# Hybrid decoder layer: output projections five slots behind their tile instead of one

### Which function is being tuned?

```python
h = rms_norm(x, norm_w)
rq, rk, rv, rg, sq, sk, sv, sg = split(h @ w_in)          # 256 256 512 512 512 128 128 512 columns
ro = retention(rotary(rq), rotary(rk), rv)                # 4 heads, chunks of 128, recurrent state
ro = group_norm(ro) * ret_norm_w * silu(rg)
so = sliding_window_attention(rms_norm(sq), rms_norm(sk), sv, sinks, rel_bias)   # window 128, 8 heads
so = so * silu(sg)
out = x + concatenate([ro, so]) @ w_out
```

### What does the change do?

The output projection of tile u is done in slot u + 5 instead of u + 1 (LAG = 5): none in slots 0 to 4, one in slots 5 to 11, two in each of slots 12, 13 and 14, and those of tiles 13, 14 and 15 after slot 15. mT gets six buffers; the four new ones lie in the landing slots st[2] and st[3] of the weights. The lower half of the output weights is no longer loaded before the loop, but one piece in each of slots 0 to 3, and rounded there, one piece per slot; its upper half comes in two transfers, in slots 0 and 1. The second load of x and the stores move with the projections. The filler matmuls are gone. Left out of the diff are the same edits in sister functions (turn_swa, proj_sg, the waits of the score matmuls) and the ScalarE line that names the last mT buffer.

```diff
--- before.py
+++ after.py
@@ -29,6 +29,8 @@
 ACT_X = 5
 
 TAIL = NT - LEAD
+LAG = 5
+NMT = 6
 NXS = 4
 NXR = 3
 NXT = 7
@@ -44,7 +46,7 @@
 W_OUT = [(1, c0, 512, c, 2) for c0 in (0, 512) for c in (0, 2)]
 PIECES = W_FRONT + W_GATES + W_OUT
 N_FRONT = len(W_FRONT)
-LATE_SLOTS = (0, 1, 2, 3, 4, 5, 6, 9, 0, 1, 2, 3)
+LATE_SLOTS = (0, 1, 2, 3, 4, 5, 6, 9, 0, 1, 0, 1)
 
 
 def piece_slot(n):
@@ -114,6 +116,23 @@
 def n_weighed(t):
 
     return n_scores(t) if t <= TAIL else n_scores(TAIL) + 3 * (t - TAIL)
+
+
+def outs_of(t):
+
+    if t < LAG:
+        return []
+    if t < TAIL:
+        return [t - LAG]
+    return [2 * t - 17, 2 * t - 16]
+
+
+assert [u for t in range(NT) for u in outs_of(t)] == list(range(NT - 1))
+
+
+def out_slot(u):
+
+    return [t for t in range(NT) if u in outs_of(t)][0]
 
 
 def build_nc():
@@ -184,8 +203,11 @@
         Pff = sb("Pff", [128, 1024])
         Pbf = [sb(f"Pbf{i}", [128, 512], BF16) for i in range(4)]
         den = [sb(f"den{i}", [128, 16]) for i in range(2)]
-        mT = [sb(f"mT{i}", [128, 8, 128], BF16) for i in range(2)]
-        mT_f32 = [m[:, :, :].rearrange("p c n -> p (c n)").bitcast(F32) for m in mT]
+        mT = [sb(f"mT{i}", [128, 8, 128], BF16)[:, :, :] for i in range(2)]
+        mT_f32 = [m.rearrange("p c n -> p (c n)").bitcast(F32) for m in mT]
+        for i in (2, 3):
+            both = st[i][:, :].bitcast(BF16).rearrange("p (a c n) -> p a c n", a=2, c=8)
+            mT += [both[:, 0, :, :], both[:, 1, :, :]]
 
         rot_a, rot_b = [t1[:, :], mT_f32[0]], [t2[:, :], mT_f32[1]]
         sq_q, sq_k = [sqj[:, 0:512], mT_f32[0]], [sqj[:, 512:640], mT_f32[1][:, 0:128]]
@@ -248,10 +270,10 @@
         def b_pv(t):
             return L_PV if t >= TAIL else B_PV
 
-        def b_out(t):
-            if t + 1 == NT:
+        def b_out(u):
+            if u == NT - 2:
                 return L_END
-            return L_O if t + 1 >= TAIL else B_O
+            return L_O if u >= TAIL - LAG else B_O
 
         def p_buffer(t, which, g):
 
...
             def turn_ret(t):
                 sp.wait_ge(g_mr, t + 1)
-                if t > 1:
-                    sp.wait_ge(p_o, 2 * t - 2)
-                sp.dma_start_transpose(out=mT[t % 2][:, 0:4, :], in_=mixed[:, 0:512]).then_inc(d_mTr, 16)
+                if t >= NMT:
+                    sp.wait_ge(p_o, 2 * (t - NMT) + 2)
+                sp.dma_start_transpose(out=mT[t % NMT][:, 0:4, :], in_=mixed[:, 0:512]).then_inc(d_mTr, 16)
 
...
@@ -436,11 +458,9 @@
             load_rot(4)
             load_w(0, C_SG)
             turn_x(LEAD + 1)
-            load_w(1, 0)
             load_x(6)
-            load_w(1, 512)
-            load_xr(0)
             load_rot(5)
+            w_out = pieces_of(1, 0) + pieces_of(1, 512)
             for t in range(NT):
                 f = t + LEAD
                 if 0 < t <= TAIL:
@@ -449,22 +469,35 @@
                     load_x(t + 7)
                 if t + 6 < NT:
                     load_rot(t + 6)
-                if t + 1 < NT:
-                    load_xr(t + 1)
+                if LAG - 2 <= t < TAIL:
+                    load_xr(t - LAG + 2)
+                if TAIL <= t < NT - 1:
+                    load_xr(2 * t - 15)
                 if f < NT:
                     turn_qk(f)
                 if f + 2 < NT:
                     turn_x(f + 2)
+                if t < 4:
+                    load_piece(w_out[t])
                 if TAIL <= t < NT - 1:
+                    store(outs_of(t)[0], 0)
+                    store(outs_of(t)[0], 1)
                     turn_swa(t)
-                if t > 0:
-                    store(t - 1, 0)
+                if LAG <= t < NT - 1:
+                    store(outs_of(t)[-1], 0)
                 if t < NT - 1:
                     turn_ret(t)
                 if f < NT:
                     turn_qn(f)
-                if t > 0:
-                    store(t - 1, 1)
+                if LAG <= t < NT - 1:
+                    store(outs_of(t)[-1], 1)
+                if TAIL <= t < NT - 1:
+                    load_xr(2 * t - 14)
+            load_xr(NT - 1)
+            store(NT - 3, 0)
+            store(NT - 3, 1)
+            store(NT - 2, 0)
+            store(NT - 2, 1)
             store(NT - 1, 0)
             store(NT - 1, 1)
             for i in range(2 * NXR):
...
@@ -543,7 +571,7 @@
                 if 0 < t <= TAIL:
                     pe.wait_ge(a_gr, t)
                 if t > TAIL:
-                    pe.wait_ge(v_ot, 2 * t - 3)
+                    pe.wait_ge(v_ot, 2 * outs_of(t - 1)[1] + 1)
                 project(t, B_RG, C_RG, 512, p_rg)
 
             def proj_sg(t):
...
@@ -663,8 +691,8 @@
                     if g == 1 and t == 0:
                         pe.wait_ge(v_kn, 2 * LEAD)
                         pe.wait_ge(a_vx, LEAD)
-                    if g == 1 and 0 < t < TAIL:
-                        pe.wait_ge(v_ot, 2 * t - 1)
+                    if g == 1 and LAG <= t < TAIL:
+                        pe.wait_ge(v_ot, 2 * (t - LAG) + 1)
                     out = b_pv(t)[g][:, 0:260].rearrange("p (h e) -> p h e", h=4)
                     for hg in range(4):
...
@@ -685,37 +713,43 @@
                     ins = pe.transpose(T_M[half][:, c * 128:(c + 1) * 128], mixed[:, lo:lo + 128], ident[:, :])
                 ins.then_inc(p_tm, 1)
 
-            ALL, UPPER, LOWER = range(8), range(4, 8), range(4)
-
-            def out_part(t, hf, chunks):
-
-                first, last_one = chunks in (ALL, UPPER), chunks in (ALL, LOWER)
-                if first and hf == 0 and t + 1 < TAIL:
-                    pe.wait_ge(a_p, n_scores(t + 2))
-                if first and hf == 1 and t + 1 < TAIL:
-                    pe.wait_ge(v_sT, 2 * t + 4)
-                if first and hf == 0 and TAIL <= t + 1 < NT:
-                    pe.wait_ge(a_gr, t + 2)
-                if first and hf == 1 and TAIL <= t + 1 < NT:
-                    pe.wait_ge(a_gs, t + 2)
-                for c in chunks:
-                    if t == 0 and c < 4:
+            def out_part(u, hf):
+
+                if u < TAIL - LAG and hf == 0:
+                    pe.wait_ge(a_p, n_scores(out_slot(u) + 1))
+                if u < TAIL - LAG and hf == 1:
+                    pe.wait_ge(v_sT, 2 * out_slot(u) + 2)
+                if TAIL - LAG <= u < NT - 2:
+                    t = out_slot(u)
+                    if u == outs_of(t)[0] and hf == 0:
+                        pe.wait_ge(a_gr, t + 1)
+                    if u == outs_of(t)[0] and hf == 1:
+                        pe.wait_ge(a_gs, t + 1)
+                    if u == outs_of(t)[1]:
+                        pe.wait_ge(v_ot, 2 * (u - 1) + hf + 1)
+                if u == NT - 2:
+                    pe.wait_ge(v_sT, 2 * NT)
+                if u == NT - 1:
+                    pe.wait_ge(v_ot, 2 * (NT - 3) + hf + 1)
+                for c in range(8):
+                    if u == 0 and c < 4:
                         last = [m for m in pieces_of(1, hf * 512) if PIECES[m][3] <= c][-1]
                         wait_cast(pe, last, c - PIECES[last][3])
-                    if t == 0 and c == 4:
+                    if u == 0 and c == 4:
                         pe.wait_ge(dwo[hf], 16)
-                    if t + 1 < NT and c == 0:
-                        pe.wait_ge(d_mTr, 16 * (t + 1))
-                    if t + 1 < NT and c == 4:
-                        pe.wait_ge(d_mTs, 16 * (t + 1))
-                    if t + 1 == NT and c == 4:
-                        pe.wait_ge(a_mT, 1)
-                    if t + 1 == NT and c == 0:
+                    if u + 1 < NT and c == 0:
+                        pe.wait_ge(d_mTr, 16 * (u + 1))
+                    if u + 1 < NT and c == 4:
+                        pe.wait_ge(d_mTs, 16 * (u + 1))
+                    if u + 1 == NT and c == 0:
                         pe.wait_ge(a_mT, 2)
-                    ins = pe.matmul(b_out(t)[hf][:, :], mT[t % 2][:, c, :], w_out_bf[:, c, hf * 512:(hf + 1) * 512],
-                                    start=first and c == chunks[0], stop=last_one and c == chunks[-1])
-                if last_one:
-                    ins.then_inc(p_o, 1)
+                    ins = pe.matmul(b_out(u)[hf][:, :], mT[u % NMT][:, c, :], w_out_bf[:, c, hf * 512:(hf + 1) * 512],
+                                    start=c == 0, stop=c == 7)
+                ins.then_inc(p_o, 1)
+
+            def output(u):
+                out_part(u, 0)
+                out_part(u, 1)
 
 
             pe.wait_ge(v_oh, 1)
@@ -771,9 +805,8 @@
                 ret_out(t)
                 proj_skv(f)
                 proj_sg(t)
-                if t > 0:
-                    out_part(t - 1, 0, ALL)
-                    out_part(t - 1, 1, ALL)
+                for u in outs_of(t):
+                    output(u)
                 attend(t)
             scores_cur(TAIL)
             for t in range(TAIL, NT):
@@ -784,21 +817,18 @@
                     ret_state(t)
```

(91 more changed lines are left out.)

### What did one profiled run look like?

The page is one execution under the profiler, slowest core; times in us unless marked ns, Lnnn a source line. Parts: engine busy times, 40 slices in busy tenths (PEclk is TensorE's granted clock), DMA queues, the critical chain, the costliest instruction groups (busy, mean ns, idle before and its releaser), DMA issues.

```text
span 295.2 us, 7105 instructions; the slowest of 8 cores (291.2 to 295.2 us)
## 1 busy us (share of the span) xinstructions
PE 265.2 (90%) x1742; PEld 130.3 (44%) x1742; DVE 183.9 (62%) x551; ACT 195.1 (66%) x380; POOL 171.3 (58%) x191
## 2 busy tenths in 40 slices
PE   0788889964699999999999999999999999899995
PEld 0633455431154545454454535354545454344352
DVE  1526895353297484748483948485757567768681
ACT  3972668629345768586777768585865659787651
POOL 2037834855483847575757575756665567646730
PEclk9999999997769999999999999999999999999999
DMA  6999999999989958767795958595535443353413
GB/s 172 294 314 322 310 299 322 230 264 230 263 150 284 214 142 186 167 173 190 158 206 148 215 122 232 102 229 130 165 80 143 115 105 98 113 162 117 128 53 144
DMA packets 62983, 55.30 MB, mean 187 GB/s; under 512 B 44288, under 2 KB 46432, under 8 KB 62944
## 3 DMA queue, kind: packets, MB, share of 16 engines
q1 hardware_dynamic: 61888, 53.80, 69.9%
q0 software_dynamic: 1056, 1.05, 2.4%
HBM read 37.14 MB, written 8.39 MB: 154 GB/s over the span
## 4 chain that ended last, share of the span: by engine, by line
PE 67%; DMA 11%; SPq 8%; issue 5%; DVE 4%; POOL 2%; ACT 2%; DVEq 0%; ACTq 0%; POOLq 0%
PE p_b L490 38%; PE p_b L715 18%; DMA s_rt<-rope 11%; SPq L372 4%; PE p_b L584 3%; SPq L388 2%; PE p_b L670 1%; PE p_b L673 1%; POOL s_Pbf L1312 1%; PE p_b L620 1%; PE p_b L652 1%; PE p_b L648 1%; SPq L347 1%; PE p_b L634 1%; DVE s_Pbf L1101 1%
## 5 line engine op out<-in xcount | busy, mean ns | idle before, releaser
L490 PE MATMUL p_b<-s_w_in_bf,s_xT 128*128 128x512 bf16 (+1 forms) x680 | 149.7, 368 | 6.4 <-DVE s_t L1042 2.8
L490 PEld LDWEIGHTS p_b<-s_w_in_bf,s_xT 128*128 128x128 bf16 x680 | 62.8, 99 | 68.5 <-issue 17.8
L715 PE MATMUL p_b<-s_w_out_bf,s_mT 128*128 128x512 bf16 x256 | 57.9, 379 | 0.1
L1312 POOL TENSOR_TENSOR s_Pbf<-s_Pff,s_EBc 128x512 bf16<-128x512 f32 x32 | 39.9, 1267 | 22.7 <-ACT s_Pff L912 22.6
L1321 POOL TENSOR_TENSOR s_mixed<-s_ys,s_gates 128x512 bf16<-128x512 f32 x16 | 20.3, 1269 | 41.5 <-ACT s_gates L890 40.0
L912 ACT ACTIVATE s_Pff<-p_b,s_mtmp 128x512 f32<-128x512 f32 x54 | 35.4, 685 | 11.2 <-POOL s_Pbf L1312 10.7
L715 PEld LDWEIGHTS p_b<-s_w_out_bf,s_mT 128*128 128x128 bf16 x256 | 24.7, 98 | 30.0 <-issue 0.9
L1080 DVE TENSOR_TENSOR s_sT<-p_b,s_par 128x256 bf16<-128x256 f32 x32 | 12.1, 419 | 29.7 <-PE p_b L620 29.7
L1154 DVE TENSOR_TENSOR s_xr<-p_b,s_xr 128x512 f32<-128x512 f32 x32 | 22.0, 689 | 11.2 <-PE p_b L715 10.6
L912 ACT ACT_TABLE_LOAD x11 | 14.1, 1283 | 21.8 <-PE p_b L584 21.8
L1312 POOL TENSOR_TENSOR s_Pbf<-s_Pff,s_EBp 128x512 bf16<-128x512 f32 x22 | 27.8, 1287 | 0.0
(11 more groups left out here) (118 smaller groups left out, 385.7 us busy)
## 6 DMA issues: line engine op xcount, KB each, us to landing
s_xs<-x SPq DMA_DIRECT2D x16, 512.0 KB, 5.1
s_xr<-x SPq DMA_DIRECT2D x16, 512.0 KB, 5.1
out<-s_xr SPq DMA_DIRECT2D x32, 256.0 KB, 2.3
s_st<-w_in SPq DMA_DIRECT2D x8, 512.0 KB, 14.4
s_rt<-rope SPq DMA_DIRECT2D x16, 256.0 KB, 5.6
s_xr<-w_in SPq DMA_DIRECT2D x6, 512.0 KB, 14.1
s_w_out_bf<-w_in SPq DMA_DIRECT2D x4, 512.0 KB, 13.3
s_st<-w_out SPq DMA_DIRECT2D x4, 512.0 KB, 11.0
```

The source lines that it names most:

```text
L490: ins = pe.matmul(out[:, 0:n], xT[t % NXT][:, c, :], w_in_bf[:, c, c0:c0 + n], start=c == 0, stop=c == 7)
L715: ins = pe.matmul(b_out(t)[hf][:, :], mT[t % 2][:, c, :], w_out_bf[:, c, hf * 512:(hf + 1) * 512], start=first and c == chunks[0], stop=la ...
L1312: pool.tensor_tensor(Pbf[2 * g + which][:, :], p_buffer(t, which, g), EB[:, g * 4:(g + 1) * 4, :].rearrange("p h i -> p (h i)"), ALU.mult) ...
```

### How fast was the old version?

| | |
|---|---|
| median of 3 runs | 297.63 us (lowest 296.12) |
| the profiled execution, span of its slowest core | 295.2 us |
| TensorE busy | 265.2 us, 90% |
| ScalarE, VectorE, GpSimd busy | 195.1, 183.9, 171.3 us |
| 16 DMA engines, busy share of the whole span | 73% (queues 69.9 + 2.4 + 0.4 + 0.3) |
| TensorE's granted clock, all of the span but slices 10 to 12 of 40 | 0.9 or more of full speed |
| the same in slices 10 to 12 | 0.7, 0.7, 0.6 |
| chain that ended last, by line | projections L490 38%, output projection L715 18%, rope table's transfer 11% |

### What happened to the run time?

The edit cost 3.8% of the run time.

The changed kernel takes 308.05 us (median of 4 runs, 306.31 to 309.59) against 297.47 us of the kernel before beside it: ratio 1.0376, 95% interval 1.0329 to 1.0424. It is slower by about 11 us. One of the four runs of the kernel before fell into a slower state of the chip (328.57 us), and all ratios here are of fast runs alone. The profiled execution spans 306.2 us (before 295.2).

A forecast was written before the change was run, and what follows sets the result against it. The prediction took TensorE to bound the kernel. Early idle, clock, idle in emptied slots, filled tail waits and dropped fillers summed as 297.6 - 6.7 - 4.5 + 5.6 - 1.5 - 1.7 = 288.8 us, range 284.0 to 295.5.

The forecast's parts named there:

- Slots without output projection: Slots 1 to 4: each loses 3.5 us of output matmuls but takes about 13.2 us, not 11.8; together +5.6 us.
- The early stall: TensorE, mostly between 60 and 85 us: idle falls from 9.2 us to 2.5 (-6.7), slowed matmuls give 4.5 back.
- two late transfers: Between 60 and 85 us: tile 6 of x and tile 5's rope table, behind output weights, hold up TensorE.
- The clock: Matmuls slowed between 60 and 85 us (mean granted clock 0.76), a little more after 85: 4.5 us back.
- The tail: End of the run: the moved projections cost the same there, but fill waits, about -1.5 us; fillers go, -1.7.
- filled waits and dropped fillers: In the tail: projections fill TensorE's waits, about -1.5 us, and the eight filler matmuls go, -1.7 us.
- The strongest way to a slower kernel: Slots 1 to 4 stay 15.3 us, 14.0 us only added to tail, stall moves: about 305 us; slower 0.06.

### Why was the prediction wrong?

The forecast was 288.8 us, 8.8 us less than before; measured were 308.05, about 11 us more than before. The change does each output projection five slots behind its tile, so it takes some 14 us of output matmuls out of slots 1 to 4 and puts them at the end, where TensorE has work throughout and they made the tail 11.2 us longer. Two things kept this from paying, and both are measured. The main cause of the loss: the output weights were rounded in the same slot that issued their load, and the waits for them cost 11 us, the whole loss; with only the rounding put one slot later the kernel took 1.0009 of the time before. The main cause that no gain was left even then: the slots that lost the matmuls did not get shorter by them, since rings of dependences of about 14.5 us stood hidden under the full slot of 15.3 us.

Below, a slot's attention step is the place where TensorE multiplies the exponentials with v. The times between these steps tell how long a slot is.

- **Slots without output projection were forecast at 13.2 us. This was the failing step, and the largest miss.** It took one idle time, the 2.10 us in which ScalarE waits for the scores in a full slot of 15.3 us, for all the room that a slot has, and so counted 2.1 us saved in each. From the attention step of slot 1 to that of slot 5 the forecast meant three times 2.1 us less than the 61.1 us before; measured were 68.0, a miss of 13.2 us. Of these, 5.6 us are waits for output weights: with the rounding a slot later it was 62.4 us. The other 7.6 us are the slots themselves. The ring that the forecast overlooked: previous scores, two projections, retention, its statistics, group norm and gates on ScalarE, two products on GpSimd, attention result on VectorE, and back. In the kernel before, 1.22 us of GpSimd work added to this ring made every full slot 0.39 us longer and the kernel 1.9% slower, although GpSimd had 3.4 us of idle right before it and TensorE showed no wait from 92 to 244 us. So the spare room of the ring was about 0.83 us, and by this ring a slot could fall only to about 14.5 us. A second ring, from the retention over the normalised result and the q/k scaling to the next q/k projection, is as long: about 14.25 us, an estimate from the 1.04 us that it had to spare. In the emptied slots TensorE stood 1.7 to 2.25 us at it each time. The other side of it: ten useless matmuls in each of the four emptied slots, 8.6 us in all, cost nothing (0.9963 of the time before with them, 1.0009 without).

- **Waits for pieces just issued weren't in the forecast at all.** Each piece was issued in its slot and rounded at the end of the same slot; GpSimd waited 13.3 us and VectorE 10.7 us in four waits each, and as both work in program order, rotation, weighting and the next tile's scaling stood behind them. With the rounding alone put one slot later, the kernel took 1.0009 of the time before instead of 1.0376. So this is 3.7% of the time, or 11 us, and as large as the whole loss. But it isn't the whole miss: without these waits the lag still gained nothing, and with neither staged pieces nor rounding it came to the same (1.0007).

- **The early stall was forecast to shrink by 11.2 us (6.7 of idle, 4.5 of clock).** From the attention step of slot 0 to that of slot 1 it was 30.0 us before and 21.4 in the changed kernel: 8.6 us less, 3.5 of which are the missing output projection, so 5.1 of the 11.2. With the rounding one slot later it was 16.4 us, and 10.1 of the 11.2 were there. So this term was nearly right but for the waits on the output weights. Its reason was right only in part: the stall was read as two late transfers behind the output weights, x and the rope table. (The 3.8 us wait taken for tile 6 of x was that for tile 7; tile 6 had 3.5.) With only tile 6 of x and the rope table put ahead of the output weights in the kernel before, these two waits were gone, but ScalarE waited 6.4 us for the next tile of x and TensorE 4.3 us for a transposed result, and the kernel took 1.0049 of its time. SyncE spent 11.25 and 8.29 us on issuing two transposing transfers there, 9.74 and 8.10 in the kernel before, and 1.2 each in the changed kernel. So more than these two stood behind the 2 MB of output weights. With the lag of five and the weights still ahead of the loop, slot 0 to slot 1 took 22.7 us, against the 16.4. In the changed kernel VectorE then stood up to 3.5 us behind a piece of them before it could rotate the next tile.

- **The clock gave back about 2 us of the 4.5 forecast.** The stretch from 60 to 85 us rose from 0.76 to 0.93 of full speed, but that from 85 to 110 us fell from 0.97 to 0.86. Over both, 14% of 40.8 us of matmuls were lost before and 10% of 35.9 after, an estimate of 5.7 and 3.6 us. The new dip follows waits of TensorE that the kernel before did not have. Without the waits for output weights, after a wait of 2.25 us for the q/k scaling, two windows of 2 us at 0.57 and 0.58 followed in which TensorE was busy throughout; after the same wait one slot earlier and one slot later the clock stayed at 1.00. With filler matmuls ahead of these waits the mean clock of the eight cores was 0.994 to 1.000 (0.980 to 0.994 without) and the kernel 0.5% faster. The Trainium skill, page "TensorE: Matmul & The Clock Gate", section "A second HAM failure mode: psum-queue depth-cycling", tells of a kernel in which frequent short idles of TensorE between groups of matmuls make the clock swing between its levels. The trace agrees in part: it has such a swing to 0.57, but not behind each of these waits.

- **The tail was right in its sum.** Forecast were 14.0 us more work less 3.2 us for filled waits and dropped fillers, 10.8; measured 11.2. TensorE's idle there fell only from 6.3 to 5.7 us, where 1.5 less was forecast.

- **The strongest way to a slower kernel was named, with half of the mechanism.** It read that slots 1 to 4 stay 15.3 us long on their dependences, work is only added to the tail, and the early stall moves; about 305 us. It was given a chance of 0.06. The dependences are what the runs show. The waits for output weights are not in it, and without them the kernel took 1.0009 of the time before, so that its 305 us lie near the measured 308.05 is in part luck. Nothing in the trace of the kernel before had excluded it: no step of the forecast followed the dependences once round a slot.

The Trainium skill, page "ScalarE: Activation LUTs", section "What ACT_TABLE_LOAD costs", puts a table load at about 1283 ns and adds a drain of about 1380 ns to each switch. The traces here have 1283 ns for the load, and one of them lies in the first ring, as the 1.26 us ahead of the gates; the drain is not seen, as the whole gap between the instructions around a load is 1.3 us.

What stays open: how much of the 0.5% that the filler matmuls gained is clock, and why, with the output weights loaded and rounded as before the change, the lag of five took as long as 1.0338. There the tail was 11.0 us longer, the attention step of slot 1 only 5.0 us earlier, and the stretch from there to slot 5 was 66.7 us; the last of these is not explained.

### What carries over to other kernels?

An engine at 100% without a wait says nothing about what the slot would be without part of its work: before work is moved out of a slot, follow the dependences once round it and add their times, for the slot can't get shorter than the longest ring. The moved work is paid for where it arrives (here 11.2 us for 14.0, with fillers of 1.7 dropped), so it is worth moving only as far as the old place gets shorter. A load and its first use on an in-order engine belong in different slots, else what is left of the transfer's flight time is added to everything that stands behind it.

### What did the runs show of the hardware?

Useless matmuls in a wait were not only free but a gain: 8.6 us of them took the kernel from 1.0009 to 0.9963 of the time before. The traces show the granted clock as one reason (0.93 between 110 and 135 us without them, 1.00 with them); that it is the only one is not shown. In the opposite direction, 1.2 us of work per slot on GpSimd, an engine busy 58% of the span, cost 1.9% of the time.
